# A second feed-forward whose gate and up projections become seven block products

**Profiler page.** The page is one execution under the profiler, slowest core; times in us unless marked ns, Lnnn a source line. Parts: engine busy times, 40 slices in busy tenths (PEclk is TensorE's granted clock), DMA queues, the critical chain, the costliest instruction groups (busy, mean ns, idle before and its releaser), DMA issues.

```text
span 2819.8 us, 31507 instructions
## 1 busy us (share of the span) xinstructions
PE 2716.5 (96%) x12336; PEld 2177.3 (77%) x12336; DVE 1532.2 (54%) x1769; ACT 1015.1 (36%) x1698; POOL 931.7 (33%) x573
## 2 busy tenths in 40 slices
PE   8999989999899999999999999998989999999997
PEld 6666768888688888888776777887758888888885
DVE  6777776643855555555644555435373334344446
ACT  6666521113533323333444243454353222222223
POOL 2433522224444433444443311134432222222225
PEclk9999999999999999999999999999999999999998
DMA  3000034433011111111112111133121111111113
GB/s 118 23 23 23 10 129 157 150 105 112 30 60 52 57 56 45 55 50 60 68 67 94 46 41 33 49 76 112 61 90 53 48 50 45 45 53 45 53 45 134
DMA packets 72051, 185.02 MB, mean 66 GB/s; under 512 B 7384, under 2 KB 20952, under 8 KB 71776
## 3 DMA queue, kind: packets, MB, share of 16 engines
q1 hardware_dynamic: 71904, 183.01, 19.5%
HBM read 167.71 MB, written 15.27 MB: 65 GB/s over the span
## 4 chain that ended last, share of the span: by engine, by line
PE 84%; DVE 7%; issue 3%; ACT 3%; POOL 2%; DMA 1%; SPq 0%; DVEq 0%; POOLq 0%; ACTq 0%
PE psum_mem L654 41%; PE psum_mem L944 14%; PE psum_mem L972 8%; PE psum_mem L716 2%; PE psum_mem L1124 2%; PE psum_mem L700 2%; PE psum_mem L1129 2%; PE psum_mem L1126 2%; PE psum_mem L751 1%; PE psum_mem L806 1%; PE psum_mem L754 1%; PE psum_mem L752 1%; PE psum_mem L1201 1%; POOL w_lo L3510 1%; PE psum_mem L1166 1%
## 5 line engine op out<-in xcount | busy, mean ns | idle before, releaser
L3510 POOL TENSOR_TENSOR w_lo<-w_raw,w_hi 128x1024 fp32r<-128x1024 f32 (+2 forms) x167 | 386.3, 2313 | 1184.1 <-ACT w_hi L1492 1138.9
L654 PE MATMUL psum_mem<-h_hi,w_hi 128*128 128x512 f32 x1392 | 436.7, 395 | 15.6 <-ACT h_hi L1526 8.8
L654 PE MATMUL psum_mem<-h_hi,w_lo 128*128 128x512 f32 x1392 | 432.9, 392 | 5.5 <-POOL w_lo L3510 5.5
L654 PE MATMUL psum_mem<-h_lo,w_hi 128*128 128x512 f32 x1392 | 432.5, 392 | 3.0 <-DVE h_lo L3332 2.7
L654 PEld LDWEIGHTS psum_mem<-h_hi,w_hi 128*128 128x128 f32 x1392 | 262.3, 190 | 74.7 <-ACT h_hi L1526 8.8
L654 PEld LDWEIGHTS psum_mem<-h_hi,w_lo 128*128 128x128 f32 x1392 | 262.9, 189 | 63.1 <-POOL w_lo L3510 8.1
L654 PEld LDWEIGHTS psum_mem<-h_lo,w_hi 128*128 128x128 f32 x1392 | 262.4, 189 | 60.6 <-DVE h_lo L3332 4.0
L1492 ACT CAST w_hi<-w_raw 128x1024 fp32r<-128x1024 f32 (+2 forms) x167 | 164.9, 987 | 386.9 <-PE psum_mem L654 360.1
L3602 POOL TENSOR_TENSOR w_lo<-w_raw,w_hi 128x512 fp32r<-128x512 f32 x154 | 213.6, 1393 | 260.6 <-ACT w_hi L1722 260.6
L2845 DVE TENSOR_TENSOR x_block<-x_block,psum_mem 128x1024 f32<-128x1024 f32 x88 | 107.3, 1219 | 94.9 <-PE psum_mem L972 94.8
L1722 ACT CAST w_hi<-w_raw 128x512 fp32r<-128x512 f32 x154 | 94.5, 620 | 149.8 <-PE psum_mem L972 67.6
(11 more groups left out here) (433 smaller groups left out, 5653.8 us busy)
## 6 DMA issues: line engine op xcount, KB each, us to landing
w_raw<-in_w_up_b SPq DMA_DIRECT2D x44, 512.0 KB, 3.2
w_raw<-in_w_in_a SPq DMA_DIRECT2D x32, 512.0 KB, 3.3
ada_raw<-in_w_ada SPq DMA_DIRECT2D x64, 256.0 KB, 3.1
w_raw<-in_w_ffn_up SPq DMA_DIRECT2D x22, 512.0 KB, 3.2
w_raw<-in_w_ffn_gate SPq DMA_DIRECT2D x22, 512.0 KB, 3.2
w_raw<-in_w_ffn_down SPq DMA_DIRECT2D x22, 512.0 KB, 3.2
w_raw<-in_w_down_b SPq DMA_DIRECT2D x22, 512.0 KB, 3.2
merged<-in_w_ada SPq DMA_DIRECT2D x32, 256.0 KB, 3.2
```

Of the source, the lines that this page charges most:

```text
L654: made = e.matmul(pairs.half(use, half), wt, x[:, half_of(half)], start=at == 0 and part == 0, stop=at == len(rhs) - 1 and part == 2, skip ...
L3510: e.tensor_tensor(w_lo[:, i, 0:width], w_raw[:, i, 0:width], w_hi[:, i, 0:width].bitcast(F32), ALU.subtract).then_inc(*S.of("w_lo", c))
```

**Timings so far.**

- median of 3 runs: 2823.03 us (2818.22 to 2823.05)
- the profiled execution's own time: 2821.55 us
- its span in the trace: 2819.8 us
- TensorE (PE) busy: 2716.5 us, 96% of the span
- TensorE weight loads (PEld) busy: 2177.3 us, 77%
- VectorE (DVE) busy: 1532.2 us, 54%
- ScalarE (ACT) busy: 1015.1 us, 36%
- GpSimd (POOL) busy: 931.7 us, 33%
- mean granted TensorE clock: 0.989
- the chain that ended last, by engine: PE 84%, DVE 7%, issue 3%, ACT 3%, POOL 2%, DMA 1%

**Computes.**

```python
def causal_dwconv(x, w, b):
    k_len, ch = w.shape
    y = lax.conv_general_dilated(
        x, w[:, None, :].astype(x.dtype), window_strides=(1,),
        padding=((k_len - 1, 0),), dimension_numbers=("NWC", "WIO", "NWC"),
        feature_group_count=ch)
    return y + b.astype(x.dtype)
...
def conv_ffn(h, w_up, conv_w, conv_b, w_down):
    u = causal_dwconv(h @ w_up, conv_w, conv_b)
    g, val = u[..., :D_FF_2], u[..., D_FF_2:]
    return (jax.nn.gelu(g, approximate=True) * val) @ w_down
...
        h = rms_norm_2(x, pre_ffn_g[l]) * (1.0 + sc2) + sh2
        y = conv_ffn(h, w_up[l], ffn_conv_w[l], ffn_conv_b[l], w_down[l])
        x = x + g2 * rms_norm_2(y, post_ffn_g[l])
```

**Patch.**

- In the second feed-forward, pairs 0 and 1 stay full products (96 matmuls each); pairs 2 to 21 are made as seven block products of 12 matmuls. The down groups stand where the first feed-forward has them.
- The block products need sums and differences of quarters of the input. They are formed while pairs 0 and 1 run: GpSimd and VectorE rebuild the input rows in `y_mem` from high and low part, form four combinations, and ScalarE and VectorE split those. Each is an instruction over 128x1024 elements.
- Per pair, VectorE also makes four combinations of weight blocks and puts partial results together; ScalarE copies three partial results out of PSUM.
- The first tap of each convolution is now a ScalarE instruction (scale and bias). Up's taps read PSUM directly; gate's read `gate_conv_in`. The copies of both to `ffn_conv_in` and the two zero columns are gone.
- For groups 1 to 8, VectorE's first two down adds stand between and behind up's two remaining taps.
- Weight fills are of 128x512 instead of 128x1024 and follow slots of their own.

The names of a pair's products, in order: `UP_LOW, SUM_2, DIFF_3, SUM_1, UP_HIGH, GATE_HIGH, DIFF_4`. Cut to its core (the functions of the first feed-forward get a parameter `of`, `"a"` for the first and `"b"` for the second, and are otherwise as they were):

```diff
@@ -511,22 +522,27 @@
...
         y = sb_in(ys, "y_mem", [P, KD, T])
         with ExitStack() as xs:
             next_row = sb_in(xs, "next_row", [P, T])
             x_mid = sb_in(xs, "x_mid", [P, KD, T])
             plain_back = sb_in(xs, "plain_row_back", [P, T])
-        with ExitStack() as ff:
-            ffn_in = [sb_in(ff, f"ffn_conv_in{i}", [P, T + 128])[:, 0:FP + T] for i in range(2)]
-            ffn_value = sb_in(ff, "ffn_value", [P, T])
-            hid_hi_b = [sb_in(ff, f"hid_hi_b{i}", [P, FFN_GROUP, T], F32R) for i in range(2)]
-            hid_lo_b = [sb_in(ff, "hid_lo_b0", [P, FFN_GROUP, T], F32R)]
-            with ExitStack() as lo:
-                hid_lo_b.append(sb_in(lo, "hid_lo_b1", [P, FFN_GROUP, T], F32R))
...
-            x_last = sb_in(ff, "x_last", [P, KD, T])
+        with ExitStack() as last:
+            hid_hi_end = sb_in(last, "hid_hi_end", [P, FFN_GROUP, T], F32R)
+            hid_lo_end = sb_in(last, "hid_lo_end", [P, FFN_GROUP, T], F32R)
+            x_last = sb_in(last, "x_last", [P, KD, T])
+        BACK_FORMS = (SUM_2, DIFF_3, GATE_HIGH)
+        with ExitStack() as raws:
+            sb_in(raws, "before_back_raw", [P, 3, KH, HALF])
+            back_raw = sb_in(raws, "back_raw", [P, 3, KH, HALF])
+        back_hi_mem = sb_in(ys, "back_form_hi", [P, 3, KH, HALF], F32R)
+        back_lo_mem = sb_in(ys, "back_form_lo", [P, 3, KH, HALF], F32R)
+        hid_hi_b = sb_in(ys, "hid_hi_b", [P, FFN_GROUP, T], F32R)
+        hid_lo_b = sb_in(ys, "hid_lo_b", [P, FFN_GROUP, T], F32R)
+        back_sums = sb_in(ys, "back_w_sums", [P, 2, HALF])
+        gate_in = sb_in(ys, "gate_conv_in", [P, T])
+        back_parts = norm_row[:, :].rearrange("p (a b) -> p a b", a=2)
         ys.close()
 
...
+        def w_source(j, of="a"):
 
             if j in (SUM_1, SUM_2):
-                return w_sums[:, 0 if j == SUM_1 else 1, :]
-            return w_raw[:, 1 if j in (DIFF_3, GATE_HIGH) else 0, half_of(j not in (UP_LOW, DIFF_3))]
+                return (w_sums if of == "a" else back_sums)[:, 0 if j == SUM_1 else 1, :]
+            return w_slot(w_raw, 2 * (j in (DIFF_3, GATE_HIGH)) + (j not in (UP_LOW, DIFF_3)), of)
...
+        def up_banks(i):
+            first = 6 - 3 * (i % 2)
+            return psum[:, first:first + 2, :].rearrange("p a b -> p (a b)")
...
+            def bank_emptied(of, i, j):
+
+                if j in (UP_HIGH, SUM_1, DIFF_4):
+                    name = {UP_HIGH: "low", SUM_1: "two", DIFF_4: "four"}[j]
+                    return (("part", (i, name) if of == "a" else ("b", i, name)),)
+                if j == GATE_HIGH:
+                    return (("gate", (i, 1) if of == "a" else ("b", i, 1)),)
+                if of == "a":
+                    if i < 2:
+                        return ()
+                    return ({UP_LOW: ("up", (i - 2, 0)), SUM_2: ("up", (i - 2, 1)), DIFF_3: ("gate", (i - 2, 0))}[j],)
+                if i == 2:
+                    return (("ffn_conv", (0, 0 if j == DIFF_3 else 1)),)
+                if i == 3:
+                    return (("ffn_conv", (0, 0) if j == UP_LOW else (1, 1)),)
+                return (("gate", ("b", i - 2, 0)) if j == DIFF_3 else ("ffn_conv", (i - 2, 1)),)
...
+            def product(i, j, blocks=range(KH), of="a"):
+
+                for event in bank_emptied(of, i, j):
...
-                        w.wait_ge(("form_lo_g" if j == GATE_HIGH else "form_lo") if part == 1 else "form_hi", (j, k))
-                        w.wait_ge("w_lo" if part == 2 else "w_hi", ("gu", i, j))
+                    high, low = (w_slot(mem, slot, of)[:, block_of(k)] for mem in (w_hi, w_lo))
+                    for part, (wt, x) in enumerate(((high, form_hi(j, k, of)), (high, form_lo(j, k, of)),
+                                                    (low, form_hi(j, k, of)))):
+                        if of == "a":
+                            w.wait_ge(("form_lo_g" if j == GATE_HIGH else "form_lo") if part == 1 else "form_hi", (j, k))
+                        elif j in BACK_FORMS + (SUM_1,):
+                            w.wait_ge("form_lo" if part == 1 else "form_hi", ("b", j, k // 2))
+                        w.wait_ge("w_lo" if part == 2 else "w_hi", (PAIR_OF[of], i, j))
                         made = e.matmul(out, wt, x, start=j <= DIFF_3 and k == 0 and part == 0,
                                         stop=k == KH - 1 and part == 2, skip_group_check=True)
                 if blocks[-1] == KH - 1:
-                    made.then_inc(*S.of("full", ("gu", i, j)))
-
...
+            def down(g, of="a"):
...
-                    down(g - 1, "w_down2", hidden("b", g - 1, hid_hi_b, hid_lo_b), "y_first" if g == 1 else "y_add")
+            firsts = [(("gate2", 0), take("w_gate2")), (("up2", 0), take("w_up2"))]
+            for use, _ in firsts:
+                for event in pairs.take(use, ()):
+                    w.wait_ge(*event)
+            for half in range(NH):
+                steps = [halved(use, n, half, lambda k, half: (
+                    h_hi[:, k, :], h_lo[:, k, :],
+                    (("h_hi", ("ffn2", k, half)), ("h_lo", ("ffn2", k, half))))) for use, n in firsts]
+                for _ in range(KD - 2 * half):
+                    for s in steps:
+                        next(s)
+                for s in steps:
+                    for _ in s:
+                        pass
+            one("w_gate2", ("gate2", 1), h_ffn2, ())
+            n = take("w_up2")
+            for event in pairs.take(("up2", 1), ()):
+                w.wait_ge(*event)
+            for half in range(NH):
+                for _ in halved(("up2", 1), n, half, lambda k, half: h_ffn2[k]):
+                    pass
+            for kind, at in FF_ORDER[PLAIN:-1]:
+                if kind == "down":
+                    down(at, "b")
+                else:
+                    for j in (UP_LOW, SUM_2, DIFF_3, SUM_1, UP_HIGH, GATE_HIGH, DIFF_4):
+                        product(at, j, of="b")
+            taken[0] = len(units)
 
 
...
+            def tap_first(i, n, source):
+
+                c, s = KF * n + i, tmp[:, (i + n) % 2, :]
+                if i == 0:
+                    w.wait_ge("h_lo", ("ffn2", KD - 1, 1))
+                elif n == 0:
+                    w.wait_ge("ffn_prod", i - 1)
+                else:
+                    w.wait_ge("hid_lo", ("b", i - 1))
+                e.activation(s, source, ACT.Identity, bias=vec("ffn_conv_b", c),
+                             scale=vec("ffn_conv_w", 2 * KF * (FFN_CONV - 1) + c)).then_inc(*S.of("tap_first", (i, n)))
...
+            def gelu(i):
+                s = tmp[:, i % 2, :]
+                w.wait_ge("ffn_conv", (i, 0))
+                e.activation(s, s, ACT.Gelu_apprx_tanh, bias=0.0, scale=1.0).then_inc(*S.of("gelu", i))
...
+            def back_hidden_high(i):
+                w.wait_ge("ffn_prod", i)
+                if i >= HID_LAST:
+                    w.wait_ge("full", ("gu2", KF - 1, DIFF_3))
+                elif i >= 2:
+                    w.wait_ge("full", ("w_down2", i // 2 - 1, KD - 1))
+                e.copy(hidden_first(hid_hi_b, hid_hi_end, i), tmp[:, i % 2, :]).then_inc(*S.of("hid_hi", ("b", i)))
...
+            def back_form_high(j, q):
+                w.wait_ge("form_g" if j in (DIFF_3, SUM_2) else "form", ("b", j, q))
+                if j == SUM_1:
+                    w.wait_ge("full", ("up2", 1, 0))
+                    source = y[:, two_rows(q), half_of(0)]
+                else:
+                    source = back_form(back_raw, None, j, q)
+                e.copy(back_form(back_hi_mem, h_hi, j, q), source).then_inc(*S.of("form_hi", ("b", j, q)))
...
+            def back_part(i, name, at):
+                e.copy(back_parts[:, at, :], gu_bank(i, {"low": UP_LOW, "two": SUM_2, "four": SUM_1}[name])).then_inc(
+                    *S.of("part", ("b", i, name)))
+
+            def plain_tap(i, n):
+                use = (("gate2", "up2")[n], i)
+                w.wait_ge("full", use if (i, n) == (1, 0) else use + (1,))
+                tap_first(i, n, pairs.whole(use))
...
+            plain_tap(0, 0)
+            plain_tap(0, 1)
+            unit()
+            gelu(0)
+            for q in range(2):
+                back_form_high(DIFF_3, q)
+            back_hidden_high(0)
+            plain_tap(1, 0)
+            for q in range(2):
+                back_form_high(SUM_2, q)
+            gelu(1)
+            fill_pair(PLAIN, UP_LOW, "b")
+            fill_pair(PLAIN, SUM_2, "b")
+            for q in range(2):
+                back_form_high(SUM_1, q)
+            for q in range(2):
+                back_form_high(GATE_HIGH, q)
+            fill_pair(PLAIN, DIFF_3, "b")
+            plain_tap(1, 1)
+            fill_pair(PLAIN, SUM_1, "b")
+            taken[0], done[0] = len(units), len(units)
+
+            for kind, at in FF_ORDER[PLAIN:-2]:
+                if kind == "down":
+                    for slot, j in enumerate((UP_LOW, SUM_2, DIFF_3, SUM_1)):
```

(248 more changed lines are left out.)

364 lines of the change are left out of this document (161 added, 203 removed).

**Outcome.** The kernel now needs 1.2% less time.

| | before | after |
|---|---|---|
| median of the runs | 2823.04 us (2818.22 to 2823.32, 4 runs) | 2787.16 us (2786.02 to 2788.12, 4 runs) |
| span of the profiled execution | 2819.8 us | 2785.2 us |
| mean granted TensorE clock | 0.989 | 0.987 |

The kernel became faster by 35.9 us; the ratio is 0.9877, with a 95% interval of 0.986 to 0.9894. The forecast was 2772 us with a range of 2763 to 2787 us, so the sign was right, the time lies just above the range, and about 15 us of the gain did not come.

The account below looks back on a forecast made before the run. TensorE's matmul chain was taken to set the time: 2823.0 - 54.4 (matmuls) - 1.5 (cadence) + 5 (start stall) - 2 = 2770 us, put at 2772 us for small waits between pairs; range 2763 to 2787 us.

Parts of the forecast that it names:

- the removed matmuls: Second feed-forward: 12 matmuls fewer in each of 20 pairs, 240 x 0.2267 = 54.4 us, all off the chain.
- the steady part: New pairs after the start: same cadence as in the first feed-forward, saving another 1 to 2 us; VectorE's passes fit.
- the wait for the fourth product: Each new pair: the copy freeing the fourth product's bank needs the second's sum; about 1 us of slack estimated.
- The strongest way to a slower kernel: VectorE's longer order delays every pair's fourth product, 3 us in each of 20, ending about 2830 us; slower 0.03.
- the stall at the start: First new pair: its fourth product waits for a sum behind VectorE's some 25 passes; 5 us, 2 to 12.
- an old wait that goes: At 2105.46 us in the kernel before: the wait for a late low part of weights goes, some 3 us back.
- The end: End of the kernel: a change of about 1 us either way.

Follow-up runs that it names:

- the new order: Against the changed kernel, only the start reordered: ScalarE and VectorE do other work before forms that need GpSimd; 2786.00 us, ratio 0.9872 to the kernel before.

**Why the prediction was right in sign and 15 us too low in time.**

**Main cause.** The block products need sums and differences of quarters of the input, the forms. The change makes them once, with 24 passes over 128x1024 elements, ten on GpSimd and fourteen on VectorE, and eight casts on ScalarE, and the two pairs that stay full products are too short to hide them. With all of that left out the kernel took 2762.7 us in place of 2787.2 us, 24.5 us less, and TensorE went from the last full pair to the first new one without a wait. With GpSimd's ten passes alone left out it took 2773.9 us, with VectorE's fourteen 2775.5 us: each engine's share costs about half.

**What held: the removed matmuls.** The forecast took 240 matmuls x 0.2267 us = 54.4 us off the chain. The trace has 240 fewer, and 38.08 us for each two new pairs.

**What held: the steady part.** It was forecast that VectorE, with about 16 us of passes per 28 us, would keep up, with about 1 us of slack at the wait for the fourth product. A pair with its half of a down group is 29.9 us of matmuls, (38.08 + 21.76) / 2, and not 28; VectorE is 60% busy, 17.8 us of it, and TensorE is full at full clock. The slack at the fourth product was 0.8 and 1.1 us in turn. The strongest way to a slower kernel, a wait of 3 us in every pair, did not happen.

**What failed: the stall at the start, put at 5 us (2 to 12).** The forecast had VectorE's queue of passes, with its waits for GpSimd, end 5 us late once, and 3 us come back for an old wait that goes, 2 us later in all. Count from a point ahead of the changed code, the start of the stretch of 57 matmuls in the output projection. The kernel before ended pair 2 at 120.6 us by that count (2141.46 - 2020.85), and with 12 matmuls fewer would have ended it at 117.9 us. The changed kernel, for which pair 2 is the first new pair, ended it at 137.6 us, 19.7 us later. The term that was mis-sized is the stall: it measured 24.9 us, 5.7 us in the normalisation ahead of pair 0 and 19.2 us in pair 2 (38.2 us in place of 19.0). It was too small by 20 us, for three reasons.

1. *GpSimd's passes were taken as free for VectorE.* Four of them run beside the normalisation, and each time a VectorE pass with two operands in SBUF stretches from about 0.7 us to between 2.3 and 2.4 us, while passes with an operand in PSUM keep their time. The normalisation ended 5.7 us later. The Trainium skill, "SBUF — State Buffer", section "SBUF: two separate sides", says that VectorE and GpSimd share a pair of ports, and that a VectorE operation with two SBUF inputs and a GpSimd operation that reads SBUF exclude each other for a whole instruction; the trace agrees, with 2.38 us for a pass that takes 0.74 us alone and that ends 0.56 us behind GpSimd's. The same happens later: six of VectorE's fourteen passes ran beside GpSimd's passes for the weights of the new pairs and took 13.7 us in place of 7.3. The forecast priced all of them at 1.22 us.
2. *The queue was counted but its start was put too early.* VectorE stood idle for 11.7 us until 2115.75 us, behind ScalarE, which in its own order waited for GpSimd's forms. Then it was busy for 27.9 us until the sum that the fourth product needs, at 2143.65 us, and that made TensorE wait 8.1 us. A second wait, of 4.2 us, the forecast did not have: ScalarE cast the pair's first weights late, behind a GELU that waited for VectorE. But mending the order brings nothing: with the idle time gone the kernel took 2786.0 us, because two of VectorE's weight sums then stretched from 0.7 us to 2.7 and 2.8 us beside GpSimd; with the sum moved forward it took 2787.7 us, because the passes it overtook were due next. The Trainium skill, "Perfetto Trace Analysis", section "Optimizing Scalar/DVE Operations", warns that moving work between GpSimd and VectorE might not help as they share a port. No run here moves a pass from one to the other; the nearest is the new order, which put passes of the two side by side and gained 1.2 us.
3. *The clock behind a wait was left out.* TensorE had been idle for 4.2 us when its granted clock stood at 0.50 from 2124 to 2130 us, the lower level, 1.2 GHz in place of 2.4; behind the 8.1 us it was 0.76 on average for 6 us. Beside 13.5 us of waits, pair 2's matmuls took 5.7 us more than in full cadence. The stall's price here was the stall and nearly half as much again.

**What came back at the start.** The wait for a late low part of weights in pair 1, at 2105 us, did go, as forecast at 3 us. So did 1.8 us that the old kernel's long stretch of matmuls had in excess: the forecast had put 1.5 us of that down to the steady part, but it belonged to the start, where the granted clock was 0.79 from 2104 to 2112 us. The window of the kernel before (span, PE, PEld, DVE, ACT, POOL busy; clock; DMA):

```profile
2104.00:2112.00 8.00, 5.25 (x15) 3.84 (x16) 5.93 (x4) 3.15 (x4) 2.46 (x1) 0.79 0.20 66
```

Pairs 0 and 1 together took 5.2 us less, and the normalisation's 5.7 us used that up: pair 1 ended at 99.4 us from the common point, against 98.9 us before. Without the forms it ended at 93.1 us.

**The end.** Forecast at 1 us either way, and in the sum as 1 us more. The last down group but one lost 2.1 us, most of it a wait for the first down adds, which for pair 21 stand behind its taps and its product on VectorE; the tail behind the down groups became 1.6 us shorter (45.5 against 47.1 us). One late weight transfer in between cost 0.7 us.

**The sum from the traces.** From the start of the 57 matmuls to the end: -54.4 + 5.7 + 19.2 - 5.2 + 0.7 + 2.1 - 1.6 = -33.5 us, and measured 798.9 - 765.3 = 33.7 us less. The medians differ by 35.9 us. Of the rest, 0.9 us stands ahead of the common point and 1.3 us is the distance of the two profiled executions from their medians.

**What to carry to other kernels.**

A one-off preparation is paid where nothing hides it: add up the passes of all engines that it needs, set them against the matmuls that run beside it, and add GpSimd's passes to those of VectorE with two inputs in SBUF, not take the longer of the two. When every engine in such a stretch is full or waits for one that is, expect a new order to move the wait and less work to remove it: two orders gave 0 and 1 us here, leaving out either engine's share gave 12 to 13. Price a TensorE wait of some microseconds with the slower matmuls behind it: 5.7 us behind 13.5 us of waits here, and 2.7 us behind 7.9 us with GpSimd's forms left out.

**What the runs showed of the hardware that was not expected.**

- VectorE and GpSimd stretch each other. A VectorE pass of 0.75 us took up to 2.4 us beside a GpSimd pass of 2.38 us and ended just behind it, and a weight sum of 0.69 us took 2.79 us; GpSimd's passes of 128x512 took 1.29 us alone and 2.27 us beside VectorE. The passes read as busy, not as waiting, so the profile's busy share hides it.
- Beside GpSimd's four passes in the normalisation only a VectorE pass with two input tiles in SBUF is hit. The pass that reads one of them from PSUM kept 0.75 us at the same time.
- The leaving out of either engine's share of the forms gave 13.2 and 11.7 us, and of both 24.5 us. The costs added up, as work on one shared resource would, and also work in a chain; the runs do not tell the two apart.
